# Queries put in residue order by VectorE at the eviction, without POOL's copies

## What was changed

VectorE's eviction of a transposed tile becomes two instructions. One takes the two Q blocks and writes them in residue order within the 512 tokens of `qs` (token 16 m + r goes to place 32 r + m); it reads PSUM with a stride of 16 elements. The other takes the two K blocks as before. The semaphore `a_qkev` counts two per tile, so all waits on it are doubled. `QTd` thus holds blocks of 512 tokens, each in residue order, and is loaded as it is into `qt` with one transfer per pair. TensorE's reads of `qt` follow the new place. POOL's copies, the staging buffers and their semaphores go, and the keys and queries of a pair share a semaphore. In `load_pair`, `ldq` is now one event at 1 tick, and `ldv16` stands at 3 ticks instead of 5.

```diff
     def load_pair(hp):
-        for n in range(4):
-            later.extend([[n + 1, ("ldq", 4 * hp + n)], [n + 4, ("pm", 4 * hp + n)]])
-        later.append([5, ("ldv16", hp)])
+        later.extend([[1, ("ldq", hp)], [3, ("ldv16", hp)]])
...
-            stg = [sb(su, "c_stg%d" % i, [128, 1024], BF16) for i in range(4)]
...
             elif kind == "TT":
-                e.wait_ge(a_qkev, x + 1)
+                e.wait_ge(a_qkev, 2 * x + 2)
...
                     if x == index[(16, hp, 0, 0)]:
-                        e.wait_ge(t_pm, 4 * (hp + 1))
-                        e.wait_ge(l_k[hp % 2], 16 * (hp // 2 + 1))
+                        e.wait_ge(l_qk[hp % 2], 32 * (hp // 2 + 1))
...
                         if d == 16:
-                            q_ = AP(qt[hp % 2], lo * S + r * 256 + qlo, [[S, 64], [1, n]])
+                            q_ = AP(qt[hp % 2], lo * S + qlo // 32 * 512 + r * 32, [[S, 64], [512, n // 32], [1, 32]])
                         elif d == 4:
-                            q_ = AP(qt[hp % 2], lo * S + r * 256 + qlo // 4, [[S, 64], [1024, 4], [1, n // 4]])
+                            q_ = AP(qt[hp % 2], lo * S + s["w"] * 480 + r * 32 + qlo // 4, [[S, 64], [128, 4], [1, n // 4]])
                         else:
-                            q_ = AP(qt[hp % 2], lo * S + qlo // 16, [[S, 64], [256, 16], [1, n // 16]])
+                            q_ = AP(qt[hp % 2], lo * S + s["w"] * 480 + qlo // 16, [[S, 64], [32, 16], [1, n // 16]])
...
-            e.tensor_copy(out=qs[g % 2][:, :, (T % 4) * 128:(T % 4 + 1) * 128],
-                          in_=bank16(turn_bank[("TT", T)], 512).rearrange("p (c t) -> p c t", t=128)).then_inc(a_qkev, 1)
+            src = bank16(turn_bank[("TT", T)], 512)
+            e.tensor_copy(out=qs[g % 2][:, 0:2, :].rearrange("p c (r m) -> p c r m", m=32)[:, :, :, 8 * (T % 4):8 * (T % 4) + 8],
+                          in_=src[:, 0:256].rearrange("p (c m r) -> p c r m", r=16, m=8)).then_inc(a_qkev, 1)
+            e.tensor_copy(out=qs[g % 2][:, 2:4, (T % 4) * 128:(T % 4 + 1) * 128],
+                          in_=src[:, 256:512].rearrange("p (c t) -> p c t", t=128)).then_inc(a_qkev, 1)
...
-                elif kind == "pm":
-                    hp, i = divmod(x, 4)
-                    if hp >= 2 and i == 0:
-                        e.wait_ge(t_S, index[(4, hp - 2, 1, 7)] + 1)
-                    e.wait_ge(l_stg[i], 16 * (hp + 1))
-                    e.tensor_copy(out=AP(qt[hp % 2], 64 * i, [[S, 128], [256, 16], [1, 64]]),
-                                  in_=AP(stg[i], 0, [[1024, 128], [1, 16], [16, 64]])).then_inc(t_pm, 1)
...
                 if kind == "ldq":
-                    hp, i = divmod(x, 4)
-                    if i == 0:
-                        p = hp // 2
-                        for s_ in l_qst:
-                            e.wait_ge(s_, 32 * 4 * (p + 1))
-                        for s_ in l_vst:
-                            e.wait_ge(s_, 16 * 8 * (p + 1))
-                        if hp >= 2:
-                            e.wait_ge(t_S, index[(4, hp - 2, 1, 7)] + 1)
-                        e.dma_start(out=kt[hp % 2][:], in_=KTd.ap()[hp]).then_inc(l_k[hp % 2], 16)
-                    if hp:
-                        e.wait_ge(t_pm, x - 3)
-                    e.dma_start(out=stg[i][:], in_=QTd.ap()[hp, :, 1024 * i:1024 * (i + 1)]).then_inc(l_stg[i], 16)
+                    hp, p = x, x // 2
+                    for s_ in l_qst:
+                        e.wait_ge(s_, 32 * 4 * (p + 1))
+                    for s_ in l_vst:
+                        e.wait_ge(s_, 16 * 8 * (p + 1))
+                    if hp >= 2:
+                        e.wait_ge(t_S, index[(4, hp - 2, 1, 7)] + 1)
+                    for dst, src_ in ((kt, KTd), (qt, QTd)):
+                        e.dma_start(out=dst[hp % 2][:], in_=src_.ap()[hp]).then_inc(l_qk[hp % 2], 16)
```

More of the change, by code:

```diff
@@ L374, in build @@
         l_cost = sems("l_cost", 2)
-        l_stg, l_k, l_mst = sems("l_stg", 4), sems("l_k", 2), sems("l_mst", 2)
+        l_qk, l_mst = sems("l_qk", 2), sems("l_mst", 2)
         l_v1, l_v4, l_v16 = sems("l_v1_", 4), sems("l_v4_", 4), sems("l_v16_", 2)
@@ L390, in build @@
         t_S, t_exp, t_mkP, t_mkD, t_pv = [sem("t_" + n) for n in ("S", "exp", "mkP", "mkD", "pv")]
-        t_pm = sem("t_pm")
         t_ln, t_rden, t_fin = [sem("t_" + n) for n in ("ln", "rden", "fin")]
@@ L555, in wait_front @@
             e.wait_ge(a_u, 16)
-            e.wait_ge(a_qkev, 32)
+            e.wait_ge(a_qkev, 64)
             for s_ in l_xst:
@@ L800, in act_fused @@
                     if x == 0:
-                        e.wait_ge(a_qkev, 96)
+                        e.wait_ge(a_qkev, 192)
                         for s_ in l_vst:
@@ L1268, in store_qk @@
             p, sg = divmod(g, 8)
-            e.wait_ge(a_qkev, 4 * g + 4)
+            e.wait_ge(a_qkev, 8 * g + 8)
             for half, dst in ((0, QTd), (1, KTd)):
```

## The computation

```
proj = x @ w_in                       # q, k, v: 12 heads of 64; conv value and gate: 256 channels each
q, k = rope(q), rope(k)               # on the first 16 of 64 dimensions of a head
for window, dilation in ((128, 1), (512, 4), (2048, 16)):
    # a query at i attends to the keys i + dilation*j, |j| <= window // (2*dilation) = 64
    o, lse = dilated_band_attention(q, k, v, dilation, 64)
attn = sum over the three of softmax(lse) * o
u = silu(layer_norm(depthwise_conv((c_val + b) * sigmoid(c_gate + b), width 31)))
m = concat(attn, u) @ w_out
x = layer_norm(alpha * x + m)
f = (silu(depthwise_conv(gate, width 3)) * up) @ w_ffn_out,  gate, up = split(x @ w_ffn_in)
x = layer_norm(alpha * x + f)
```

## Where the time went without the edit

| | us |
|---|---|
| median of 3 runs | 2180.95 |
| all three | 2179.84, 2180.95, 2364.57 |
| profiled execution | 2174.87 |
| its span (slowest core) | 2173.3 |
| the other cores' spans | 2151.9 to 2169.0 |
| TensorE, VectorE, ScalarE, POOL busy | 1926.3, 1151.1, 868.8, 473.7 |

### Its profile

One profiled execution on the slowest core, in us unless ns is written; L12 is line 12 of the kernel. 1 busy time (PEld: TensorE's weight loads), 2 busy tenths in 40 slices (PEclk: granted clock), 3 DMA queues, 4 the chain that ended last, 5 costly groups with the idle time before them and its releaser, 6 DMA issues.

```text
span 2173.3 us, 43718 instructions; the slowest of 8 cores (2151.9 to 2173.3 us)
## 1 busy us (share of the span) xinstructions
PE 1926.3 (89%) x15296; PEld 1150.2 (53%) x15296; DVE 1151.1 (53%) x1993; ACT 868.8 (40%) x1245; POOL 473.7 (22%) x769
## 2 busy tenths in 40 slices
PE   6898799788998998883599999999999999999996
PEld 3454466365664545562255555655555555555562
DVE  4443466265654645552456564665646656465552
ACT  3332355355566766773233232332323323233230
POOL 9200521422214142222300202102021020210202
PEclk9999999799999999976799999999999999999998
DMA  8872858785573535245843453534535445353441
GB/s 183 221 213 86 225 139 184 115 165 146 134 163 59 110 62 118 69 68 112 209 156 131 165 181 119 182 132 159 182 121 178 138 152 188 122 175 116 146 146 59
DMA packets 242886, 311.24 MB, mean 143 GB/s; under 512 B 141040, under 2 KB 178032, under 8 KB 241776
## 3 DMA queue, kind: packets, MB, share of 16 engines
q1 hardware_dynamic: 172624, 249.70, 37.8%
q0 software_dynamic: 70048, 58.73, 14.1%
HBM read 261.19 MB, written 83.89 MB: 159 GB/s over the span
## 4 chain that ended last, share of the span: by engine, by line
PE 67%; DVE 9%; issue 8%; ACT 6%; DMA 6%; SPq 1%; POOL 1%; DVEq 0%; ACTq 0%; POOLq 0%
PE ps L723 14%; PE ps L706 10%; PE ps L712 10%; PE ps L488 7%; PE ps L584 5%; PE ps L684 5%; PE ps L641 4%; PE ps L495 2%; PE ps L624 2%; DVE d_tt L1084 2%; DMA d_mx<-mixTd 2%; DVE d_y L1065 2%; DVE d_aT L1043 2%; PE ps L608 2%; PE ps L620 1%
## 5 line engine op out<-in xcount | busy, mean ns | idle before, releaser
L712 PE MATMUL ps<-d_x1T,d_wb 128*128 128x512 bf16 x1408 | 336.0, 380 | 27.4 <-DVE d_aT L1043 27.4
L706 PE MATMUL ps<-d_x1T,d_wb 128*128 128x258 bf16 x2816 | 346.2, 274 | 1.6 <-POOL d_x1T L1216 1.6
L862 ACT ACTIVATE d_tt<-ps,s_pp 128x512 f32<-128x512 f32 x176 | 136.8, 777 | 499.9 <-PE ps L706 499.9
L706 PEld LDWEIGHTS ps<-d_x1T,d_wb 128*128 128x128 bf16 x2816 | 275.3, 98 | 73.6 <-issue 1.9
L723 PE MATMUL ps<-d_wfo_b,d_aT 128*128 128x512 bf16 x1408 | 305.2, 379 | 0.0
L1084 DVE SCALAR_TENSOR_TENSOR d_tt<-ps,s_pp,d_tt 128x512 f32<-128x512 f32 x176 | 131.9, 749 | 193.1 <-ACT d_tt L862 193.1
L723 PEld LDWEIGHTS ps<-d_wfo_b,d_aT 128*128 128x128 bf16 x1408 | 137.7, 98 | 166.2
L712 PEld LDWEIGHTS ps<-d_x1T,d_wb 128*128 128x128 bf16 x1408 | 131.1, 97 | 171.5 <-issue 34.6
L994 DVE TENSOR_TENSOR c_pt<-c_pt,s_m 128x1024 bf16<-128x1024 bf16 (+1 forms) x192 | 144.0, 750 | 134.8 <-ACT c_pt L784 133.3
L584 PE MATMUL ps<-c_qt,c_kt 64*128 64x64 bf16 (+3 forms) x1992 | 174.7, 229 | 19.2 <-ACT c_pt L784 14.5
L784 ACT ACTIVATE c_pt<-ps 128x1024 bf16<-128x1024 f32 (+1 forms) x192 | 184.2, 989 | 11.6 <-PE ps L584 9.9
(11 more groups left out here) (129 smaller groups left out, 2542.4 us busy)
## 6 DMA issues: line engine op xcount, KB each, us to landing
d_wb<-wfis SPq DMA_DIRECT2D x176, 512.0 KB, 3.9
a_xf<-x SPq DMA_DIRECT2D x32, 512.0 KB, 5.3
p_xs<-xTd SPq DMA_DIRECT2D x64, 256.0 KB, 4.3
d_xr<-x SPq DMA_DIRECT2D x32, 512.0 KB, 6.2
x1d<-d_y POOLq DMA_DIRECT2D x32, 512.0 KB, 5.3
d_x1r<-x1d SPq DMA_DIRECT2D x32, 512.0 KB, 4.1
out<-d_y POOLq DMA_DIRECT2D x32, 512.0 KB, 3.8
wfis<-w_fi POOLq DMA_DIRECT2D x44, 256.0 KB, 7.2
```

The costliest lines, as they stand in the source:

```text
L706: i = e.matmul(bank(2 * (n % 2) + half, 258), lhsT=w[:, dc, 0:128], rhs=x1Ts[:, dc, half * 256: half * 256 + 258], start=(dc == 0), stop=( ...
L712: i = e.matmul(bank(4 + n % 2), lhsT=w[:, dc, 128:256], rhs=x1Ts[:, dc, 1:513], start=(dc == 0), stop=(dc == 7))
L862: e.activation(out=tt_[n % 3][:], in_=AP(ps, (n % 2) * 1024 + 1, [[4096, 128], [512, 2], [1, 256]]), func=AF.Identity, scale=pp[:, 72 + c ...
```

## Forecast, written ahead of the run

TensorE, busy 89% of the span, was taken as the bound, with only its idle tenth in the first half movable. Terms +3 - 8.2 - 4 = -9.2 us gave 2171.8 on the median, said as 2172; range 2152 to 2192.

## Measured

Run time went down by 0.81%.

The changed kernel takes 2162.76 us, the median of 4 runs (2160.74 to 2166.22). The kernel before took 2179.84, 2180.95 and 2187.21 in the same session, and 2364.57 once, a run in a slower state of the chip that all comparisons leave out. The ratio is 0.9919 [0.9902, 0.9935], so the change gives back 18 us [14, 21]. The forecast was 9 us of gain and 2172 us: the right sign and half the size.

What follows compares the result with a forecast made beforehand.

Steps and rivals of the forecast that it cites:

- The eviction: VectorE's split copy of transposed tiles: 0.45 us more per tile, 43 us over 96, mostly hidden; +3 us on the path.
- the other 23 cases: Tiles, of 96, where VectorE does not idle before the next rotation; if cover is missing there, the eviction costs 10 us.
- The collisions: POOL's copies stretch VectorE's rotations and mask multiplications, delaying TensorE; removing them gains 8.2 us, bounds 0 and 26.
- the accounting pair by pair: Collision gains: prefill 2.4 us, pair 1 1.2, pair 2 1.7, pair 3 0, pair 4 2.9, pair 5 0.
- The transfers behind the copies: MLP weight transfers queued on POOL behind copies go earlier, away from the next pair's loads: 4 us gained, bounds 0 and 7.9.
- Six transfers in a row behind the second weight load: In pair 1, transfers issued behind the projection's weight load on the same queue, while TensorE waits for it anyway: 0.
- The loads of Q: SP's queue: 24 staging loads of 256 KB become 6 of 1 MB, V's residue-16 load two steps earlier: 0.
- the score products: TensorE's scores read Q in runs of 16 or 32 elements, judged as fast as contiguous: 0.
- the last rival: Q's new placement slows the 576 score products of residue 16 by 20 ns each: +12 us, 2184; chance 0.04.
- the wait near 231 us: TensorE's wait for VectorE's rotation in the prefill, 3.18 us before, was to fall under 2 us.
- Given back: Rival: shortened waits in the first half only uncover the next; 2181 us, between 2176 and 2184; chance 0.22.
- More comes back: Rival: all stretched operations and DMA waits were on the path, and idle time cost clock: -31 us, 2150; chance 0.12.

## Looking back

### Why the prediction was right in sign and half in size

*The eviction: forecast +3, measured about 0.* The cost was taken as 0.45 us a tile and is 0.28. The K copy was right to 1 ns (0.28 for 279). The Q copy was taken at 0.59 us from the final multiplication and takes 417 ns, its lower bound from the V eviction. The final multiplication is still at 1023 ns, so what makes it slow is not in every strided read of PSUM: its stride is 128 bytes where the Q copy's is 32, its elements are f32, and it has a second input. Which of these it is was not tried. The share on the path was probably too high as well. Neither one copy less nor one more moved the time by an amount that shows, with the collisions or without. The tightest pair, the two kernels with the copies at their old times, allows 1 us at most for the split. So the cover is not missing in the other 23 cases to an extent that counts.

The Trainium skill's rule on PSUM lines (SBUF — State Buffer, "Door 1: The DMA port swizzle") speaks of matmuls. Carried over to VectorE it would have meant the full 0.59 us, and with 417 ns the trace disagrees for this copy.

*The collisions: forecast 8.2, measured 8.5 (give or take 5).* This is the kernel with all but the eviction put back against the one that only holds the transfers (0.9991 less 0.9952). The mechanism is shown, since the stretched operations go with the copies and return with them. The near equality of the sizes is in part luck. The kernel that holds the transfers has longer store waits than the one before (10.2 us in the mean against 4.2), so the 8.5 us are rather too small and the 7.6 below too large. The size is also bound to the copies' timing: with all four behind the whole load they cost 14.6 to 15.7 us. And the cost does not follow the total stretch: 19 us of it came with 14.6 us of time, 26 us with 8.5. Which of the stretched operations are on the path, and whether the copies cost in some other way too, was not separated. So the accounting pair by pair, with its zeros for pairs 3 and 5, is untested. The runs give only the sum of the six pairs.

The trace shows a rotation that waits for a POOL copy and ends with it (1.77 us, 0.29 without), while PSUM evictions keep their time. The Trainium skill (SBUF — State Buffer, "Who interferes with whom") has it that a VectorE instruction with two SBUF inputs contends with a GpSimd instruction that reads SBUF, and that the port pair they share is an exclusive lock. The trace agrees; the rotation of 5.67 us above also shows that VectorE need not get its turn between two copies.

*The transfers behind the copies: forecast 4, measured 7.6 (give or take 7).* The point estimate is near the upper bound of 7.9, and the interval includes the forecast. 4 was taken because only pair 2's waits had been followed. The effect named was seen: the waits for the store, 16.6 us when the transfers are held, are gone when they are not. The 8.7 us with the copies in do not confirm the size, as they came without these waits.

*Six transfers in a row behind the second weight load: forecast 0, probably a loss.* The step said that TensorE waits for that load anyway. It does, but the wait grew from 14.6 to 18.8 us (15.2 to 19.6 between the held and the free kernel of one session, 4.4; in the means of the cores 13.5 to 15.8, 2.3). The one wait on POOL gave 6 to 7 us. So the net gain of 7.6 us already contains a loss here, of some 2 to 6 us.

*The loads of Q, 0, and the score products, 0:* both held within the intervals (0.9918 with the old loads; 1.0007 with only Q's place changed). That was the last rival, at 0.04.

The sum of the measured terms is 0 + 8.5 + 7.6 = 16 us, against 18 [14, 21] seen. This agreement is no test, because the two terms share the kernel with the transfers held and are differences along one chain. The other 2 us are the difference between the kernel before and the one with only the eviction, which is within its interval. The point estimates put the missing 9 us at 3 from the eviction, 4 net from the transfers, and 2 in that rest. With intervals of 4 to 7 us on each term, no single one is shown to be the one that was mis-sized.

Of the signs named in advance, these came: two evictions a tile, at 0.417 us (0.4 to 0.6 was named) and 0.279; no POOL copy; the wait near 231 us under 2 us (1.71); issues in sixes; no wait for the store at 487 us. TensorE's idle time from 215 us to 8 us behind the last mask fell by 5.8 us (110.1 to 104.2) instead of 9, and its busy time there, named as unchanged, by 5.2 (682.9 to 677.8). The warning of six transfers in a row that make something late came true too, though neither for a store nor for an x load: it was the weight load ahead of them. "Given back" (2181) failed, since what was uncovered was not as late. "More comes back" (2150) had the right direction, but the stretched operations gave back less than their 26 us.

### What to carry to other kernels

A wait that nobody else depends on still holds up what stands behind it in its engine's queue. When an engine's instructions are removed, write down what stood behind them, where it goes now, and which transfers are in flight there. Work added to an engine that is idle ahead of every use may be free, and doubling it in one more run bounds its cost. Adding a removed piece of work back is a good test, but look in its trace whether it came back at the same time and with the same waits. Space that a change frees may be worth as much as the work it removes: here the next weights, loaded early largely into the staging buffers' space, gave 16 us beside the change's own 18. And look at all eight cores: the growth of the wait for the weights was 4.2 us on the slowest ones and 2.5 in the mean.

### What the runs showed of the hardware

- A VectorE copy of 256 bf16 columns out of PSUM takes 279 ns contiguous and 417 ns at a stride of 16 elements (32 bytes), where 256 contiguous f32 columns take 418 ns. So the strided bf16 copy is no slower than a contiguous f32 one.
- POOL copies of 128x1024 that read at a stride (2.07 us each) hold up a VectorE operation with two SBUF inputs until they end, and in a row they add up. The longest rotation, 5671 ns with a median of 292, waited for three of them, as did a mask multiplication of 7167 ns (median 682). Copies out of PSUM kept their 402 to 426 ns.
- A load of eight chunks issued by POOL took 16.2 us from its issue to the first scores behind it with nothing behind it on its queue, 17.4 with two transfers of 256 KB behind it and 19.9 with six (means of eight cores; the slowest cores 17.6, 19.3 and 23.5). A load that is already issued can be made late by what is issued after it.
- While TensorE waited for that load its granted clock in the stretch fell to 0.54, between its levels of 1.2 and 2.4 GHz. With the wait gone it was 0.89.
